# A fused decoder block on 8 cores: weight casts behind the first x load, and another eviction of the down projection

**Trace summary.** The page is one execution under the profiler, slowest core; times in us unless marked ns, Lnnn a source line. Parts: engine busy times, 40 slices in busy tenths (PEclk is TensorE's granted clock), DMA queues, the critical chain, the costliest instruction groups (busy, mean ns, idle before and its releaser), DMA issues.

```text
span 2286.3 us, 26103 instructions; the slowest of 8 cores (2260.5 to 2286.3 us)
## 1 busy us (share of the span) xinstructions
PE 1756.6 (77%) x7953; PEld 785.9 (34%) x8112; DVE 641.1 (28%) x1060; ACT 681.1 (30%) x1242; POOL 359.1 (16%) x409
## 2 busy tenths in 40 slices
PE   0165669797898869887897869987798869878695
PEld 0022224343343334343343334433343334433342
DVE  0231411134214241144213242044313242043311
ACT  0223212143331433233331423133331533223321
POOL 1020111111202012011202012021112012021011
PEclk9997779898899989999898789999898989987898
DMA  9979998341454235351443234442353334441251
GB/s 127 147 137 152 157 183 174 100 148 48 139 159 136 81 111 180 102 163 58 146 149 125 93 111 134 129 152 74 133 162 116 115 111 144 124 148 60 88 166 56
DMA packets 192999, 288.02 MB, mean 126 GB/s; under 512 B 20064, under 2 KB 112224, under 8 KB 192736
## 3 DMA queue, kind: packets, MB, share of 16 engines
q1 hardware_dynamic: 175520, 258.42, 36.3%
q0 software_dynamic: 17344, 27.92, 10.9%
HBM read 297.42 MB, written 44.56 MB: 150 GB/s over the span
## 4 chain that ended last, share of the span: by engine, by line
PE 65%; DVE 8%; ACT 8%; DMA 7%; issue 4%; SPq 3%; POOL 3%; another core or an unknown queue 1%; DVEq 0%; ACTq 0%; POOLq 0%
PE pm L248 61%; PE pm L249 3%; DVE tmpn L278 3%; POOL xb L268 3%; DMA ring<-s_wup 2%; DMA ring<-s_wout 2%; PE tr L253 2%; SPq L435 2%; DMA ring<-s_win 2%; ACT rec L264 1%; ACT htok L264 1%; DMA sink<-attn_sinks 1%; DVE xb L268 1%; ACT rl L264 1%
## 5 line engine op out<-in xcount | busy, mean ns | idle before, releaser
L248 PE MATMUL pm<-hT,ring 128*128 128x512 bf16 x3255 | 748.3, 389 | 72.4 <-DMA ring<-s_wup 25.7
L248 PE MATMUL pm<-ring,act 128*128 128x512 bf16 x2504 | 587.1, 391 | 35.2 <-ACT ffsb L283 23.4
L248 PEld LDWEIGHTS pm<-hT,ring 128*128 128x128 bf16 x3328 | 331.5, 100 | 483.2 <-issue 114.4
L248 PEld LDWEIGHTS pm<-ring,act 128*128 128x128 bf16 x2560 | 254.0, 100 | 349.4 <-issue 79.0
L264 ACT ACTIVATE rl<-pm 128x512 f32<-128x512 f32 x320 | 191.4, 598 | 515.9 <-PE pm L248 515.9
L268 POOL TENSOR_TENSOR act<-rl 128x512 bf16<-128x512 f32 x128 | 133.2, 1041 | 652.4 <-ACT rl L264 652.4
L253 PE MATMUL tr<-ident,htok 128*128 128x128 bf16 x512 | 48.6, 251 | 216.9 <-DVE htok L278 171.8
L268 DVE TENSOR_TENSOR act<-rl 128x512 bf16<-128x512 f32 x128 | 88.7, 693 | 423.7 <-ACT rl L264 423.7
L248 PE MATMUL pm<-ring,hT 128*128 128x512 bf16 (+1 forms) x501 | 109.8, 381 | 110.1 <-DVE stats L268 52.1
L268 POOL TENSOR_TENSOR xb<-xb,tmpn 128x1024 f32<-128x1024 f32 x32 | 75.0, 2343 | 543.8 <-DVE stats L268 530.5
L268 POOL TENSOR_TENSOR act<-t 128x512 bf16<-128x512 f32 x64 | 81.2, 1268 | 489.1 <-DVE t L268 489.0
(11 more groups left out here) (79 smaller groups left out, 990.8 us busy)
## 6 DMA issues: line engine op xcount, KB each, us to landing
ring<-s_wup SPq DMA_DIRECT2D x256, 256.0 KB, 5.7
ring<-s_wdn SPq DMA_DIRECT2D x256, 256.0 KB, 3.7
ring<-s_win SPq DMA_DIRECT2D x128, 256.0 KB, 5.1
xb<-x SPq DMA_DIRECT2D x32, 512.0 KB, 8.6
ring<-s_wout SPq DMA_DIRECT2D x64, 256.0 KB, 4.9
y<-xb SPq DMA_DIRECT2D x32, 512.0 KB, 2.7
ring<-s_win SPq DMA_DIRECT2D x64, 192.0 KB, 2.3
ring<-s_win SPq DMA_DIRECT2D x64, 128.0 KB, 2.1
```

The lines of the kernel that those rows point to most:

```text
L248: return nc.tensor.matmul(out, lhsT=lhsT, rhs=rhs, start=start, stop=stop)
```

**Starting point.**

| | before |
|---|---|
| time, median of 3 (lowest to highest) | 2286.87 us (2285.33 to 2289.59) |
| profiled execution: its own time, span of its slowest core | 2287.34 us, 2286.3 us |
| spans of the 8 cores | 2260.5 to 2286.3 us |
| granted TensorE clock, mean of a core | 0.903 to 0.907 |
| TensorE matmul busy | 1756.6 us (77%) |
| VectorE, ScalarE, GpSimd busy | 641.1, 681.1, 359.1 us |

**Reference program.**

```python
for l in range(DEPTH):                      # DEPTH 1, x (16, 2048, 1024) float32
    h = _rmsnorm(x, g_mix_pre[l])
    proj = jnp.einsum('bsd,de->bse', h, w_in[l]) + b_in[l]            # 1024 -> 3328
    u_pool, q, k, v, gates = jnp.split(proj, IN_SPLITS, axis=-1)
    y_pool = _multiscale_pool(u_pool, w_pool[l], pool_scale[l])
    ...                                     # partial rotary on q, k
    y_attn = _sliding_window_sink_attention(q, k, v, attn_sinks[l])   # 8 heads, 2 kv heads, window 128
    g = jax.nn.sigmoid(gates)
    merged = (g_pool * jnp.einsum('bsc,cd->bsd', y_pool, w_branch_pool[l])
              + g_attn * jnp.einsum('bsc,cd->bsd', y_attn, w_branch_attn[l]))
    mix = jnp.einsum('bsd,de->bse', merged, w_out[l])
    x = x + _rmsnorm(mix, g_mix_post[l])
    h2 = _rmsnorm(x, g_mlp_pre[l])
    ff = jnp.einsum('bsf,fd->bsd',
                    jnp.square(jax.nn.relu(jnp.einsum('bsd,df->bsf', h2, w_up[l]))), w_down[l])
    x = x + _rmsnorm(ff, g_mlp_post[l])
```

**Change tried.** The first seven cast groups are issued after the four loads of the first x and wait for them. In the down projection, the first half is copied out of PSUM by ScalarE and VectorE in turn before the squares are taken, from the copy in SBUF. In the second half the scaled results go to ffsb in place and to one of two rl buffers, instead of to the one tmpn, and the add to x is made in two halves on GpSimd. After each tile the rotation of the double banks is set so that the next QKV projection begins with pm2.

```diff
--- before.py
+++ after.py
@@ -317,19 +317,18 @@
                                 for r0 in range(0, DFF, 1024)]
     NGROUPS = 13
 
-    def issue_casts(groups):
-        for g in groups:
+    def issue_casts(groups, after=()):
+        for n_, g in enumerate(groups):
             parts = cast_groups[g]
 
             def fn(parts=parts):
                 return [nc.gpsimd.dma_start(out=d_, in_=s_) for (d_, s_) in parts]
-            S.add("pool", fn, [], [("scr", g)], dma_sem="cast%d" % g, ninc=len(parts))
+            S.add("pool", fn, list(after) if n_ == 0 else [], [("scr", g)], dma_sem="cast%d" % g, ninc=len(parts))
 
     pre_ops = []
     op = S.add("pool", lambda: nc.gpsimd.dma_start(out=wpool[:], in_=w_pool.rearrange("g c d -> c g d")),
                [], ["wpool"], dma_sem="pre")
     pre_ops.append(op)
-    issue_casts(range(0, 7))
 
     cst_ops = []
 
@@ -763,9 +762,10 @@
             if nh == 0:
                 for tb in range(4):
                     ps_ap = pm[tb // 2][:, (tb % 2) * 512:(tb % 2 + 1) * 512]
+                    copy("act" if tb % 2 == 0 else "dve", ffsb[:, tb, :], ps_ap, [("ps", tb)], [("ffsb", tb)])
+                for tb in range(4):
                     ss, ss_res = newstat()
-                    actf(rl[:, tb % 2, :], ps_ap, AF.Square, [("ps", tb)], [ss_res, ("rl", tb % 2)], accum=ss)
-                    copy("act", ffsb[:, tb, :], ps_ap, [("ps", tb)], [("ffsb", tb)])
+                    actf(tmpn[:, 0:512], ffsb[:, tb, :], AF.Square, [("ffsb", tb)], [ss_res, "tmpn"], accum=ss)
                     ssh.append((ss, ss_res))
                 ckpt("dn_ev0")
             else:
@@ -773,26 +773,28 @@
                     b = xbuf * 4 + tb
                     ps_ap = pm[tb // 2][:, (tb % 2) * 512:(tb % 2 + 1) * 512]
                     ss1, ss1_res = newstat()
-                    actf(rl[:, tb % 2, :], ps_ap, AF.Square, [("ps", tb)], [ss1_res, ("rl", tb % 2)], accum=ss1)
+                    actf(tmpn[:, 512:1024], ps_ap, AF.Square, [("ps", tb)], [ss1_res, "tmpn2"], accum=ss1)
                     ss0, ss0_res = ssh[tb]
                     sst, sst_res = newstat()
                     tt("dve", sst, ss0, ss1, ALU.add, [ss0_res, ss1_res], [sst_res])
                     r, r_res = rms_scale(sst, sst_res)
-                    stt("dve", tmpn[:, 0:512], ffsb[:, tb, :], r, gpost2[:, 0:512], ALU.mult, ALU.mult,
-                        [("ffsb", tb), r_res, "gpost2"], ["tmpn"])
-                    if 'nopsstt' in KNOB:
-                        stt("dve", tmpn[:, 512:1024], ffsb[:, tb, :], r, gpost2[:, 512:1024], ALU.mult, ALU.mult,
-                            [("ffsb", tb), r_res, "gpost2"], ["tmpn2"])
-                    else:
-                        stt("dve", tmpn[:, 512:1024], ps_ap, r, gpost2[:, 512:1024], ALU.mult, ALU.mult,
-                            [("ps", tb), r_res, "gpost2"], ["tmpn2"])
-                    tt("pool", xb[:, b, :], xb[:, b, :], tmpn[:], ALU.add, [("x", b), "tmpn", "tmpn2"], [("x", b)])
+                    rb = tb % 2
+                    stt("dve", ffsb[:, tb, :], ffsb[:, tb, :], r, gpost2[:, 0:512], ALU.mult, ALU.mult,
+                        [("ffsb", tb), r_res, "gpost2"], [("ffsb", tb)])
+                    stt("dve", rl[:, rb, :], ps_ap, r, gpost2[:, 512:1024], ALU.mult, ALU.mult,
+                        [("ps", tb), r_res, "gpost2"], [("rl", rb)])
+                    tt("pool", xb[:, b, 0:512], xb[:, b, 0:512], ffsb[:, tb, :], ALU.add,
+                       [("x", b), ("ffsb", tb)], [("x", b)])
+                    tt("pool", xb[:, b, 512:1024], xb[:, b, 512:1024], rl[:, rb, :], ALU.add,
+                       [("x", b), ("rl", rb)], [("x", b)])
                     if 'nostore' not in KNOB:
                         store_y(i, tb)
+        full_ctr[0] = 2
 
     try:
         ckpt("pre")
         load_x(0)
+        issue_casts(range(0, 7), after=[("x", b_) for b_ in range(4)])
         front(0)
         ckpt("front")
         for i in range(ntiles):
```

**After the run.** Faster: a run takes 3.6% less time than it did.

| | before | after |
|---|---|---|
| time, median, run side by side | 2284.95 us | 2200.67 us |
| ratio, 95% interval | | 0.9639 [0.9614, 0.9663] |
| spans of the 8 cores in the profiled execution | 2260.5 to 2286.3 us | 2180.8 to 2196.3 us |
| mean of these spans | 2274.0 us | 2191.1 us |
| TensorE matmul busy, slowest core | 1756.6 us (77%) | 1759.6 us (80%) |

The account below looks back on a forecast made before the run. TensorE was taken to bound the kernel where fed, but to stand still behind PSUM eviction where the change acts. Savings of 72 + 10 + 15 + 8 + 5 + 5 = 115 us gave 2172, stated as 2176 us, range 2140 to 2215.

Parts of the forecast that it names:

- the 82 that were forecast there: Seven tile boundaries: 72 us of TensorE's waiting saved, plus 10 us from the low-clock restart mostly going.
- the start: First tile: x lands much earlier but the first cast starts some 30 us later; gain 5 us, give or take 20.
- the end: End of the last tile: the same chain of 4.0 us steps shortens by about 5 us.
- The first half: After the down projection's first half: faster copies save 15 us of waits and perhaps 8 us of low clock.
- 72 us of waits: Seven tile boundaries: TensorE's waits for PSUM banks shrink to about 0.6 us each, 72 us saved.
- 10 us of low clock: Tile boundaries: the restart at granted clock 0.55 for some 4 us should mostly go, 10 us more saved.
- some 2.3 us: Second half's eviction: a block costs two products of 0.75 us and the norm's short steps, instead of 4.0 us.
- 0.6 us of waiting: Each of seven boundaries: about this much TensorE waiting left, as the next tile begins on idle pm2.
- one sum for the buffers and for the start on pm2: Tile boundaries: 72 us of waits saved by ffsb, two rl buffers and the start on pm2, not split.
- 15 us of waits: After the first half: TensorE's 23.4 us of waits for ScalarE's copies fall to about 8, 15 saved.
- 8 of clock: After the first half: perhaps 8 us saved of the low clock (0.69) that follows the waits.
- way to 2300 us: Counter-case: casts ending 35 us later starve the first tile, DVE's late eviction takes back the boundary's gain; slower 0.03.

**Why the prediction was right, and which of its terms were not.**

It forecast 2176 us, a loss of 111 us; measured were 2200.67 us, a loss of 84, within the range of 2140 to 2215. The direction and the place were right: TensorE stood still behind the eviction of the down projection's PSUM banks. The stages show 43.5 us less at the seven tile boundaries and 34.3 us less at the eviction of the first half, 77.8 of the 83 us that the mean span lost. The size was not right: the boundaries came out 38.5 us short of the 82 that were forecast there, the start 7.7 and the end 2.9 short of theirs. The first half gave 11.3 us more than forecast, and 5.7 came where nothing was counted. That these 17 us made up for a part was luck: without them the time would have been some 2218 us, just past the range.

**The boundaries: forecast 72 us of waits and 10 us of low clock, measured 43.5 us.** The step that failed was that a block of the second half would cost some 2.3 us, and that 0.6 us of waiting would be left at each boundary. TensorE's waits went from 75.7 to 41.8 us, which is 6.0 us left at each of the seven. The main cause is that GpSimd's adds hold DVE up: with the adds left out, the boundaries took 126.8 us, 74.6 less than before and near the 82 forecast; with them they took 157.9.

First, the buffers that let DVE go on while GpSimd adds put the two engines side by side, and there the adds hold DVE up. In the kernel before, one buffer made DVE wait for each add, so its products and sums never met one. After, DVE's product of two SBUF operands takes 1119 ns in the mean instead of 752, its one-element sum 672 instead of 152, and a block 3.43 us. With GpSimd's adds left out they took 751 and 152 ns, a block 2.24 us, the boundaries 31.1 us less and TensorE's waits there 19.9 us: the 2.3 us were right for a DVE that is alone. The page "SBUF — State Buffer" of the Trainium skill (section "SBUF: two separate sides") says that VectorE and GpSimd share a pair of SBUF ports, and that of a VectorE instruction with two SBUF inputs and a GpSimd instruction that reads SBUF, whichever starts first has the pair for its whole length while the other waits. The trace agrees: the sum ends with the add (431.81 and 431.80 us), and the product with an operand in PSUM keeps its 740 ns.

The low clock was hardly won back, and that hangs on the adds too. Over the seven boundaries TensorE worked 45.1 us at its lower level (1.2 GHz, against 2.4) before, 38.3 after, and 12.8 with the adds left out. At half speed the first step is worth 3.4 us, of 10 forecast, and the second some 13. At the first boundary of the changed kernel the granted clock is 0.53 from 434 to 441 us, behind a wait of 3 us, as it was 0.55 behind the waits of 10.7 and 3.4 us before.

Second, and smaller (7.4 us of the 38.5), even with the adds left out 19.9 us of waits stay, 2.8 at each boundary instead of 0.6. Only the block on pm2 has its banks free; it takes 3.26 us at the full clock, and then TensorE waits for the first two blocks of the eviction, and later for the last two. A gain that the sum did not count stands against it: TensorE's wait for DVE's eviction of the QKV projection went from 10.7 to 4.3 us (core 6).

**What carries the boundary's gain.** The prediction gave one sum for the buffers and for the start on pm2. Taken apart, the start on pm2 is the larger: without it the boundaries took 27.4 us more (ratio to before 0.9783 instead of 0.9639), with the old single buffer 15.5 us more (0.9716). A tile that began with pm1 had to wait for the third and fourth block of the eviction, a single wait of 9.6 us even with the faster eviction.

**The first half: forecast 15 us of waits and 8 of clock, measured 34.3 us.** The mechanism is the one forecast: the copies came ahead of the squares and went to two engines, the waits fell from 23.4 to 1.4 us, and the low clock behind them (0.69) is gone (1.00). Both terms were too small: 22 us of waits, and 24.6 us of work at the lower level, which at half speed had cost 12.3. With the old order put back alone, the stage took 36.6 us more.

**The end of the last tile: forecast 5 us, measured 2.1.** Same cause as at the boundary: 3.43 us a block, and GpSimd's adds on the chain. Without the adds it took 9.8 us instead of 18.4.

**The start: forecast a gain of 5 us, give or take 20; none is seen.** The first tile up to the end of its first half takes 394.8 us against 392.1. x does land earlier: its four loads take 7 us from issue to landing instead of 34 on the same core, and the first pooling projection comes 19.8 us sooner. But the casts begin 25 us later (27.58 instead of 2.55 us) and stand in front of every weight that the first mixer reads, so the rest of that mixer takes 25.9 us longer. With the casts put back to the very start alone, the ratio was 0.9636 against 0.9639. The prediction's way to 2300 us had all loads of the first tile bound by the casts, and the tile starved. The first half of it was right; but TensorE's waits in that tile are no longer in total than before (186.4 against 189.5 us, means of the cores).

**The rest.** 5.7 us came off the mixers, up projections and first halves of the other tiles, which the prediction didn't count. 5.2 of them lie between the pooling and the up projection, where TensorE's waits on DVE's act, the tile with the attention's output, fell from 46.9 to 41.5 us (means of the cores). With the old rotation of the double banks put back alone this stretch was 5.9 us longer again and the waits 46.9 us, so they belong to the change of the rotation.

**What to carry to other kernels.**

When a matmul stage is followed at once by one that uses other PSUM banks, start the next on the bank that the first left free; here that one line was worth more (27.4 us) than the faster eviction (15.5 us). When a buffer is doubled so that two engines may run together, price their instructions as they run together, not from a trace in which one waits for the other: here a step of 0.75 us became 1.24, which with the lengthened sums cost 31.1 us at the boundaries. A transfer that is put behind another moves the wait to its own readers; look for them before you count the gain of the one that goes first.

**What the runs showed of the hardware.**

In these traces a GpSimd add of two SBUF operands and a DVE instruction with two SBUF operands don't run side by side, however small the latter: a sum of one element for each partition took 0.84 us, against 0.15, because it ended only when the add did. A DVE instruction with one operand in PSUM and one in SBUF ran beside the same add at its usual 0.74 us.

The clock did not answer to such stops in the same way each time. At the first boundary of the changed kernel TensorE stood still for 3.04 us and came back at 0.53, as shown above. At the second it stood still for 3.05 us, ran the next block at 1.00, stood still twice more (0.89 and 3.04 us), and only then came back at a lower clock:

```profile
684.26 2.55 PE L248 MATMUL pm<-ring,hT 128*128 128x256 bf16 x15 [3.05 <-DVE rl L278]
687.69 0.38 PE L248 MATMUL pm<-ring,hT 128*128 128x512 bf16 x1 [0.89 <-DVE rl L278]
691.12 7.79 PE L248 MATMUL pm<-ring,hT 128*128 128x256 bf16 x31 [3.04 <-DVE rl L278]
```

The three stretches behind the first of these stops, on the slowest core:

```profile
684.20:687.00 2.80, 2.55 (x15) 1.40 (x15) 2.21 (x4) 0.87 (x3) 1.93 (x2) 1.00 0.32 129
687.00:691.00 4.00, 0.38 (x1) 0.10 (x1) 3.41 (x6) 0.29 (x1) 3.07 (x3) 0.84 0.42 169
691.00:699.00 8.00, 7.79 (x31) 3.90 (x31) 7.69 (x18) 0.00 (x0) 5.50 (x13) 0.66 0.43 156
```

So the stops of some 3 us that were left hardly won the clock back: over the seven boundaries TensorE still worked 38.3 us at the lower level, against 45.1 behind the stops of up to 10.7 us before. With the adds left out the waits for these banks were 1.9 us at most, and 12.8 us of such work remained. Behind the first half, where the stop all but went away, none remained, against 24.6 us.
